# Rotation of queries and keys moved into the Hyena stage, barriers at attention's head removed, one core

**Profiler page.** The page is one execution under the profiler, slowest core; times in us unless marked ns, Lnnn a source line. Parts: engine busy times, 40 slices in busy tenths (PEclk is TensorE's granted clock), DMA queues, the critical chain, the costliest instruction groups (busy, mean ns, idle before and its releaser), DMA issues. The chain is left out here.

```text
span 2423.2 us, 37968 instructions
## 1 busy us (share of the span) xinstructions
PE 2211.4 (91%) x15957; PEld 1343.5 (55%) x15958; DVE 817.9 (34%) x1615; ACT 296.8 (12%) x636; POOL 119.3 (5%) x138
## 2 busy tenths in 40 slices
PE   6999889799999999999889889889999878888997
PEld 4445568644444444447578753239983323325997
DVE  2798656413556555343645320110010101001001
ACT  3010431111000000211311120010000000000001
POOL 0000112112000000100122100000000000000000
PEclk9999989999999999999988889999999999999999
DMA  9455000023434343233000179998859999999850
GB/s 359 150 175 155 1 2 4 3 70 109 155 121 173 122 143 128 87 70 114 8 3 3 37 269 405 409 406 356 298 210 393 409 406 409 406 410 406 353 205 19
DMA packets 198908, 482.17 MB, mean 199 GB/s; under 512 B 34369, under 2 KB 87832, under 8 KB 198377
## 3 DMA queue, kind: packets, MB, share of 16 engines
q1 hardware_dynamic: 197737, 477.11, 53.1%
q0 software_dynamic: 1024, 2.89, 0.4%
HBM read 478.88 MB, written 1.05 MB: 198 GB/s over the span
## 5 line engine op out<-in xcount | busy, mean ns | idle before, releaser
L1332 PE MATMUL bank<-hT,ring 128*128 128x512 f32 x704 | 306.6, 597 | 3.4 <-ACT hT L1700 3.4
L1380 PE MATMUL bank<-hT,ring 128*128 128x512 f32 (+1 forms) x704 | 263.6, 535 | 0.0
L1332 PEld LDWEIGHTS bank<-hT,ring 128*128 128x128 f32 x704 | 134.5, 191 | 174.1 <-issue 172.2
L1380 PEld LDWEIGHTS bank<-hT,ring 128*128 128x128 f32 x704 | 133.3, 190 | 127.4 <-issue 122.6
L1475 PE MATMUL bank<-ring,work 128*64 128x512 f32 (+1 forms) x768 | 146.2, 528 | 23.3 <-DMA ring<-in_moe_w_gate 8.7
L2649 DVE TENSOR_TENSOR work<-work,bank 128x512 f32<-128x512 f32 (+1 forms) x24 | 14.9, 621 | 438.0 <-PE bank L1475 438.0
L1342 PE MATMUL bank<-work,ring 128*128 128x512 f32 x352 | 152.7, 592 | 0.0
L1475 PEld LDWEIGHTS bank<-ring,work 128*64 128x64 f32 x768 | 54.9, 140 | 111.4 <-issue 82.8
L1342 PEld LDWEIGHTS bank<-work,ring 128*128 128x128 f32 x352 | 66.9, 190 | 84.2 <-issue 68.6
L1484 PE MATMUL bank<-work,ring 128*128 128x144 f32 x832 | 109.0, 286 | 0.1
L1546 PE MATMUL bank<-ring,work 128*64 128x512 f32 x384 | 89.8, 600 | 18.1 <-DMA ring<-in_moe_w_down 18.1
(11 more groups left out here) (353 smaller groups left out, 2705.7 us busy)
## 6 DMA issues: line engine op xcount, KB each, us to landing
ring<-in_moe_w_down SPq DMA_DIRECT2D x128, 512.0 KB, 14.6
ring<-in_moe_w_gate SPq DMA_DIRECT2D x112, 512.0 KB, 14.3
ring<-in_w_mod SPq DMA_DIRECT2D x96, 512.0 KB, 5.8
ring<-in_moe_w_up SPq DMA_DIRECT2D x96, 512.0 KB, 14.4
work<-in_moe_w_up SPq DMA_DIRECT2D x96, 512.0 KB, 14.7
qz<-in_moe_w_gate SPq DMA_DIRECT2D x80, 512.0 KB, 14.3
work<-in_moe_w_down SPq DMA_DIRECT2D x64, 512.0 KB, 13.8
ring<-in_w_in SPq DMA_DIRECT2D x38, 512.0 KB, 4.8
```

Source lines behind the costliest of these rows:

```text
L1332: last = T.matmul(ps[2 * ft + which][:, lo:N_TOK], wide(sg + which)[:, k, ft * P:(ft + 1) * P], hT[:, k, lo:N_TOK], start=(k == 0), stop=( ...
L1380: last = T.matmul(ps[n % 4][:, t0:N_TOK], wide(s)[:, k, half * P:(half + 1) * P], hT[:, k, t0:N_TOK], start=(k == 0), stop=(k == KT - 1))
```

**Starting point.**

| | value |
|---|---|
| time, median of 3 | 2424.7 us (2423.08 to 2425.49) |
| the profiled execution: its time, its span | 2425.2 us, 2423.2 us |
| TensorE matmul busy (PE) | 2211.4 us, 91% |
| weight load busy (PEld) | 1343.5 us, 55% |
| VectorE busy (DVE) | 817.9 us, 34% |
| ScalarE busy (ACT), GpSimd busy (POOL) | 296.8 us, 119.3 us |
| granted TensorE clock, mean of the span | 0.961 |

**Task.**

```python
def rope_1d(x, pos):
    ...
    return jnp.concatenate([a * cos - b * sin, b * cos + a * sin], axis=-1).astype(x.dtype)

def hyena_stream(p, conv_w, spec, skip):
    z = centred_depthwise_conv(p, conv_w).astype(jnp.float32)
    v, x1, x2 = jnp.split(z, 3, axis=-1)
    y = x1 * bidir_long_conv(v, spec[:, 0], skip[0])
    y = x2 * bidir_long_conv(y, spec[:, 1], skip[1])
    return y.astype(p.dtype)

# in reference(), per layer
    mod_x = jnp.split((silu_c @ w_mod[layer] + b_mod[layer])[:, None, :], N_MOD, axis=-1)
    ...
    hy_x = hyena_stream(px[4], hy_conv_w[layer], hyena_filter_spectrum(L, *hy_p), hy_skip[layer])
    sw_q_x = axial_rope(px[5].reshape(B, L, SW_Q_HEADS, SW_HEAD_DIM), row, col)
    sw_k_x = axial_rope(px[6].reshape(B, L, SW_KV_HEADS, SW_HEAD_DIM), row, col)
    ...
    sw_x = window_attention_latent(sw_q_x, sw_k_x, sw_v_x, sw_k_c, sw_v_c, sw_sink[layer]).astype(x.dtype)
```

**Modification.** The rotation's four matmuls go between the two spectra of order 0, into banks 6 and 5 in place of 0 and 1, and VectorE's three operations per tile go two tiles after the first product of order 0 and two ahead of the last output multiply. The multiply by the cosines and the add follow the same order as before; semaphores `rot_ready` and `rot_done` are new. The scratch of the rotation moves onto the columns of `first_turn`. Two of the three barriers between Hyena and attention's scores are gone on each engine. `late_mod()` moves from the end of layer 0's attention to ahead of VectorE's first products; in layer 0 the third and fourth matmul wait for it, as it reads bank 5.

```diff
--- before.py
+++ after.py
@@ -235,7 +235,7 @@
         SC_BUFS, SC_BANKS = 3, (0, 1, 6)
         sc, at = carve(after_proj, SC_BUFS, N_TOK)
         pT, at = carve(at, 2, N_TOK)
-        rot, at = carve(at, 4, SEQ)
+        rot = first_turn.rearrange("p (a n) -> p a n", a=4)
         st, at = carve(at, SC_BUFS, 8)
         sqb, at = carve(at, 2, N_TOK)
         unit, at = carve(at, 2, N_TOK)
@@ -338,7 +338,6 @@
             ]
 
         ROW_LOADS, FILTER_LOADS = 14, 6
-        HY_PHASES = 1
         HY_INV = (4, 7)
         FILTER_PE, FILTER_DVE, FILTER_ACT = 5, 5, 4
 
@@ -368,6 +367,7 @@
         hy_turned, ut_copied, x1_copied = sem("hy_turned"), sem("ut_copied"), sem("x1_copied")
         freq_ready, prod_ready = sem("freq_ready"), sem("prod_ready")
         inv_ready, ut_ready = sem("inv_ready"), sem("ut_ready")
+        rot_ready, rot_done = sem("rot_ready"), sem("rot_done")
         sq_ready, sum_ready = sem("sq_ready"), sem("sum_ready")
         unit_ready, unit_used = sem("unit_ready"), sem("unit_used")
         ln_ready = sem("ln_ready")
@@ -955,6 +955,12 @@
                 if layer == 0:
                     fold(first_part, MOD_GROUPS - MOD_FIRST, 0)
                 spectrum(0, 0)
+                for i in range(4):
+                    if i == 2 and layer == 0:
+                        pe.wait_ge(mod_final, 2)
+                    src = qT[:, i, SEQ:N_TOK] if i < SW_TILES else kT[:, SEQ:N_TOK]
+                    T.matmul(ps[6 - i // 2][:, i % 2 * SEQ:(i % 2 + 1) * SEQ], con[:, K_ROT:K_ROT + P], src,
+                             start=True, stop=True).then_inc(rot_ready, 1)
                 spectrum(0, 1)
                 inverse(0, 0)
                 inverse(0, 1)
@@ -965,12 +971,6 @@
                 link.end_phase()
 
             def attention(layer):
-                for i in range(4):
-                    src = qT[:, i, SEQ:N_TOK] if i < SW_TILES else kT[:, SEQ:N_TOK]
-                    T.matmul(ps[i // 2][:, i % 2 * SEQ:(i % 2 + 1) * SEQ], con[:, K_ROT:K_ROT + P], src,
-                             start=True, stop=True)
-                link.end_phase()
-                link.end_phase()
                 base, todo = ATT_BASE[layer], jobs(layer)
 
                 def scores(n):
@@ -2212,10 +2210,21 @@
                     ve.wait_ge(dve_chain, done)
                     ve.wait_ge(prod_ready, hy_no(layer, b, order))
 
+                def rotate(i):
+                    x_ = qT[:, i, SEQ:N_TOK] if i < SW_TILES else kT[:, SEQ:N_TOK]
+                    ve.wait_ge(rot_ready, 4 * layer + i // 2 * 2 + 2)
+                    V.tensor_tensor(rot[:, i, :], ps[6 - i // 2][:, i % 2 * SEQ:(i % 2 + 1) * SEQ], con[:, K_SIN:K_SIN + SEQ], ALU.mult)
+                    tt(x_, x_, con[:, K_COS:K_COS + SEQ], ALU.mult)
+                    V.tensor_tensor(x_, x_, rot[:, i, :], ALU.add).then_inc(rot_done, 1)
+
                 for b in range(2):
                     ve.wait_ge(hy_turned, hy_no(layer, b))
                     V.tensor_copy(x1t[:, :, hy_cols(lo, b)], pair_of(ps[2 * b + 1], w)).then_inc(x1_copied, 1)
+                if layer == 0:
+                    late_mod()
                 products(0, 0)
+                rotate(0)
+                rotate(1)
                 products(0, 1)
                 for b in range(2):
                     ve.wait_ge(inv_ready, hy_no(layer, b, 0))
@@ -2225,6 +2234,9 @@
                 products(1, 0)
                 products(1, 1)
                 for b in range(2):
+                    if b:
+                        rotate(2)
+                        rotate(3)
                     ve.wait_ge(inv_ready, hy_no(layer, b, 1))
                     n, st_ = len(hy_members(lo, b)), 1 if lo else b
                     i, seg_ = b if lo else 0, slice(st_ * SEQ, (st_ + 1) * SEQ)
@@ -2234,13 +2246,6 @@
                 link.end_phase()
 
             def attention(layer):
-                link.end_phase()
-                for i in range(4):
-                    x_ = qT[:, i, SEQ:N_TOK] if i < SW_TILES else kT[:, SEQ:N_TOK]
-                    tt(rot[:, i, :], ps[i // 2][:, i % 2 * SEQ:(i % 2 + 1) * SEQ], con[:, K_SIN:K_SIN + SEQ], ALU.mult)
-                    tt(x_, x_, con[:, K_COS:K_COS + SEQ], ALU.mult)
-                    tt(x_, x_, rot[:, i, :], ALU.add)
-                link.end_phase()
                 base, todo = ATT_BASE[layer], jobs(layer)
 
                 def bufs(n):
@@ -2294,8 +2299,6 @@
                         outputs(it - 3)
                     if it % 2 == 1 and 3 <= it and (it - 3) // 2 < 2 * PAIRS:
                         to_unit((it - 3) // 2)
-                if layer == 0:
-                    late_mod()
                 link.end_phase()
 
             def gate_inputs(layer):
@@ -2784,10 +2787,6 @@
                 last_layer = layer == N_LAYERS - 1
                 po.wait_ge(mod_final, 2 * layer + 1)
                 modulated(0, 0, 2 * layer)
-                for _ in range(HY_PHASES):
-                    link.end_phase()
-
-                link.end_phase()
                 link.end_phase()
                 for i in range(2 * PAIRS):
                     if i >= 2:
```

**Estimate beforehand.** The prediction took the engines to work in series at attention's heads: 15.2 us removed less 5.9 us returning in the Hyena gives 9.3 us, so 2424.7 - 9.3 = 2415.4 us, range 2410.5 to 2419.5 us.

**After the run.** Change in run time: -0.72%.

| | before | after |
|---|---|---|
| time, median of 5 executions | 2423.8 us (2423.1 to 2425.5) | 2407.3 us (2402.0 to 2411.3) |
| ratio, 95% interval | | 0.9928 (0.9909 to 0.9948) |
| profiled execution: time, span | 2425.2 us, 2423.2 us | 2402.3 us, 2400.5 us |
| mean granted clock of the profiled execution | 0.961 | 0.970 |
| matmul busy (PE), VectorE busy (DVE) | 2211.4 us, 817.9 us | 2195.5 us, 816.3 us |

The kernel is 16.5 us faster. The profiled execution is one of the quick ones, 5 us under its median. The new kernel scatters over 9 us where the first five executions of the old one scattered over 2.4 us; but 25 later executions of the old one scatter over 11 us (2422.8 to 2433.7), so the scatter is not new.

The account below looks back on a forecast made before the run.

Parts of the forecast that it names:

- the work's part: Hyena and attention's heads, both layers: 15.2 us of serial work removed less 5.9 us coming back, net 9.3 us faster.
- the rotation's chain: Attention's head: TensorE's 2.0 us and VectorE's 5.1 us run in series; 7.6 us go per layer, 15.2 us in all.
- What comes back in the Hyena: Rotation work moved into the Hyena costs 2.5 us in layer 0 and 3.4 us in layer 1, 5.9 us together.
- The modulation entries: They leave layer 0's attention end for idle time of VectorE; nothing was counted for them.
- I see nothing behind that would take it back: later stages start earlier by as much: Stages behind attention's heads: they only start earlier, keeping the 9.3 us gain; no further change counted.
- strongest way to a slower kernel: Behind the head, denser work lowers TensorE's clock from 0.87 to 0.80: stage about 11 us longer, kernel 2426 us.

**Why the prediction missed: the sum of the work nearly held, and stages behind it gave 6 us more.**

The forecast was 2415.4 us (2410.5 to 2419.5); the kernel took 2407.3 us. The direction and the mechanism of the work's part were right. What the forecast put at nothing, a gain in the stages behind, was not nothing, and by it the time lies 3 us below the range: the work's part as measured, 10.5 us, would have given 2414.2 us, inside it.

- **Main cause of the gain: the rotation's chain left attention's head.** The forecast said that 7.6 us go in each layer. From the end of the Hyena's last multiply to the first scores 7.73 us passed before in layer 0 and 7.72 us in layer 1, and 0.09 and 0.08 us after. This held, and it is 15.3 us before what comes back.
- **What comes back in the Hyena.** The forecast said 2.5 us in layer 0 and 3.4 us in layer 1. From the Hyena's start to the scores layer 0 went from 40.4 to 35.0 us and layer 1 from 25.9 to 21.2 us, so 2.2 and 2.9 us came back. The places were right: the half of VectorE's twelve operations ahead of the second product delays the second inverse, the other half is hidden in layer 0 (0.74 us of idle time left) and not in layer 1. The terms were 0.3 and 0.5 us too large, because the operations overlap: of a tile's three, one waits for the one before it and starts 0.45 us behind it, and the others start after 0.34 us, where the forecast took 0.42 us for each. The net sum of the two heads is 10.1 us, where the forecast had 9.3 us.
- **The modulation entries.** The forecast counted nothing for them. They had stood 0.4 us on the path at the end of layer 0's attention, and are hidden now.
- **The step that failed: "I see nothing behind that would take it back: later stages start earlier by as much".** They also got shorter. 16.5 us of gain stand against 10.5 us of work taken away, and the other 6 us came in attention and DeltaNet, which run the same matmuls in less time where TensorE's granted clock is higher. Part of it can be put in place. Before, the engine stood still for 5.6 us ahead of the scores; the granted clock fell from 1.00 to 0.50 (2.4 to 1.2 GHz) while it waited, and six pieces of the first scores took 3.78 us. After, they took 1.98 us, which is 1.8 us less in each layer. Over all executions the mean granted clock rose from 0.962 to 0.968.
- **The clock was named, but with the wrong sign.** The forecast's strongest way to a slower kernel was that denser work would lower the clock from 0.87 to 0.80. The profile before gave no ground for that sign: the clock was 0.88 in a stretch where TensorE worked only 2.0 of 7.7 us, and 0.87 in one where it worked 125 of 136 us. In the rows below it fell while the engine waited. By "TensorE: Matmul & The Clock Gate" of the Trainium skill, section "Part 1: The HAM clock gate (the "warmup" mystery)", the throttled state is the default and activity lifts it; the traces agree (1.00 in the new kernel's Hyena, where TensorE is busy for 32.6 of 35.0 us, and 0.50 after the pause in the old one).

The fall of the clock in the kernel before, in stretches of 2 us around the head of layer 0 (the column before the last two is the granted clock):

```profile
258.00:260.00 2.00, 0.00 (x0) 0.00 (x0) 1.86 (x5) 0.00 (x0) 0.00 (x0) 1.00 0.00 0
260.00:262.00 2.00, 0.00 (x0) 0.00 (x0) 1.86 (x5) 0.00 (x0) 0.00 (x0) 0.94 0.00 0
262.00:264.00 2.00, 0.42 (x2) 0.42 (x4) 1.76 (x5) 0.00 (x0) 0.39 (x1) 0.50 0.00 0
```

How far the pause itself explains it was measured. With a pause of the same kind put back into the new kernel, which lengthened the chain by 11.5 us, it became 21.5 us slower (2427.0 against 2405.5 us). With the same pause but six matmuls for TensorE in it, it took 2421.8 us. So of the 10 us beyond the chain, some 5 us went when TensorE worked in the pause; the intervals of the two results just overlap, and in their traces attention was no shorter for it (105.4 and 105.5 us for both layers). The other 5 us are not explained. Filling the pause of the old kernel gave 2.5 us (ratio 0.9995, 0.9986 to 1.0004), which may be nothing, and with nine matmuls in place of six, which made the two pauses longer by 5.0 us together, it became 4.9 us slower.

Three things are therefore shown, and one is open. With an idle pause ahead of the scores, in the old kernel and in the new one with a pause put back, the first scores ran at the low clock (3.78 us) in both layers; in every kernel without a pause or with matmuls in it they took 1.98 us. Where the fall was avoided altogether, attention of layer 0 took 59.8 and 60.3 us against 62.2 and 62.8 with an idle pause, and the old kernel's layer 1 took 40.9 us against 43.5, so one such fall costs about 2.5 us. And putting delay back at the head takes back the whole gain, the part beyond the work included. Open is how much of the 6 us is TensorE's idleness and how much the delay itself, as it moves where the low clock of DeltaNet falls. What the traces show is where the rest can hide: DeltaNet, with the same instructions, took 147.7 us in one execution of the new kernel and 153.8 us in another, at clocks of 0.88 and 0.83. The same section of the Trainium skill says that the number of slow matmuls at a kernel's start differs from run to run of one kernel; what differs here is a stage in the middle of one.

**What to carry to other kernels.**

Where TensorE stands still for some microseconds behind a barrier, look at the granted clock and the durations just behind the stop. If they show the low level, the stop may cost more than its length: here the first scores alone lost 1.8 us in each layer, and the stages behind gave 6 us on top of 10.5 us when the stop went, of which a part is tied to the stop. Small serial work at the head of a stage belongs into idle time of the stage before it, but it costs there whatever exceeds the idle time just ahead of a dependent operation: read those gaps one by one (2.98 us held six operations, 1.57 us did not). Where a stage takes 6 us more or less in two executions of one program, one trace of each kernel is not enough: compare medians of several executions and their mean clocks.

**What the runs showed that was not expected.**

- Work that fills a pause puts the fall of the clock off and does not always avoid it. With a pause put back into the new kernel and nine matmuls for TensorE in it, attention of layer 0 kept a clock of 1.00 throughout, and that of layer 1 did not (0.92 over the stage); with six the clock fell in the first steps of attention, where TensorE waits for the softmax (layer 0: 0.76 over the first ten us, against 0.59 with the idle pause). The new kernel, with no pause, has the same fall there, and a short one; this is its row for the ten us from the first scores.

```profile
258.80:268.80 10.00, 7.74 (x27) 3.74 (x28) 5.84 (x18) 5.59 (x13) 3.07 (x3) 0.83 0.00 0
```

- A matmul of 128x512 in 32 bits shows as two pieces of 0.59 us, but back to back the pair costs 0.89 us (nine took 7.99 us) and its pieces overlap. The mean duration of a row is not the spacing.
